# A new order of ScalarE's work in a step of the attention stage

## The chip, the cores and the metric

The kernel runs on one core of one Trainium2 chip. The metric is the device time of one execution in microseconds. Three runs of the kernel before are shown, and one more execution was profiled.

## What is computed

One layer of a hybrid backbone: a modulated RMS norm, one input projection, four mixers side by side, and one output projection. The change lies in the stage that computes mixer A (attention) and, beside it, the scan of mixer D. Mixer A for the 4096 latent tokens, a grid of 64 x 64, 4 heads of 64 channels, is softmax attention over an 8 x 16 window of neighbours (local keys, with a learned bias) and all 512 cached context keys at once:

```python
s_lat = jnp.einsum('bhrqd,bhrikd->bhrqik', qg, kg).astype(jnp.float32)
s_lat = jnp.where(col_ok[:, None, :], s_lat + bias.astype(jnp.float32), -jnp.inf)
s_ctx = jnp.einsum('bhrqd,bhcd->bhrqc', qg, ck).astype(jnp.float32)
s_all = jnp.concatenate([s_lat.reshape(b, h, rows, GRID_W, n_lat), s_ctx], axis=-1)
p = jax.nn.softmax(s_all, axis=-1).astype(v.dtype)
o = (jnp.einsum('bhrqik,bhrikd->bhrqd', p_lat, vg)
     + jnp.einsum('bhrqc,bhcd->bhrqd', p[..., n_lat:], cv))
```

The 256 prompt tokens attend to each other without a window. Mixer D is a chunked linear recurrence in two directions, whose chunk products are spread over the same tiles.

## The kernel before

The program runs stage after stage: modulation, two projection stages over 34 token tiles, the attention and scan stage, a Fourier stage, an output stage. Each engine has its own written-out order of work, and semaphores tie the orders together; no scheduler moves anything.

In the attention stage (`attention_scan_stage`) a tile is 8 x 16 queries on 128 partitions. 32 grid tiles in 8 blocks of four and then two prompt tiles follow one another (`query_tiles`); blocks 2 to 5 run inside a hardware loop. A unit is one head of one tile; unit v of tile i and head h has the number 4i + h. Two sets of buffers alternate by head.

A step for a unit, by engine:

- TensorE (`turn`, `scores`, `values`): transposes the unit's probabilities, local keys first (L1241) and context keys after (L1246), into the banks `a_ps_t`; computes the scores of the unit two ahead (L1230 to L1233); multiplies the transposed probabilities with the values into `a_ps_o` (L1267). `a_ps_o` is one bank that all units share, so `values` for unit v waits until units up to v - 1 have been scaled and copied out of it (`pe.wait_ge(o_done, v + 1)`, with `o_done` starting at 1), as well as for both copies of the transposed probabilities (`t0_sb`, `t1_sb`). Behind the values of heads 0, 1 and 3 come the scan's products (L1276, L1284, L1295).
- VectorE: copies the local half of the transposed probabilities (L1390), finds the maximum of the scores of the unit two ahead (L1341 to L1349), and does its part of the scan (L1355, L1363, L1370).
- ScalarE: copies the context half of the transposed probabilities (L1205); takes the two exponentials of the unit two ahead, over the local keys (L1176, which waits for the maximum) and over the context keys (L1177, whose end releases the transposes); scales the step's output by the reciprocal of the sum into `a_o_sb` (L1187, `scale_out`). For head 0 the copy of the scan's output of the tile before (L1194, `copy_scan`) follows the copy of the probabilities; `values` of head 0 waits for it.
- GpSimd orders the queries and keeps the scan's states (L1115, L1132, L1136).
- SyncE issues all loads and stores: in the iteration of tile i it issues the loads of tile i + 1 (values, scan data), in three of four tiles a share of the next block's queries or keys, and then the store of tile i, which waits for all four scaled outputs of that tile. Loads of a later tile stand behind that store.

Of the kernel before, what the change touches and what calls it, by code (L numbers as in the profile page):

```python
# [20 lines left out]
ACT = mybir.ActivationFunctionType  # L21
# [14 lines left out]
NH = 4  # L36
# [20 lines left out]
N_WIN = WIN_KR * WIN_KC  # L57
# [786 lines left out]
def query_tiles(eng):  # L844

    block = lambda jb: 7 if jb == 0 else jb - 1
    for jb in range(2):  # L850
        for c in range(4):
            yield jb * 4 + c, jb, block(jb), c, jb % 2
    with eng.Fori(1, 3) as n:
        for s in range(2):
            for c in range(4):
                jb = n * 2 + s
                yield jb * 4 + c, jb, jb - 1, c, s
    for jb in range(6, 8):
        for c in range(4):
            yield jb * 4 + c, jb, block(jb), c, jb % 2  # L860
    for c in range(2):
        yield 32 + c, 8, None, c, 0


def attention_scan_stage(nc, io, keep):
# [18 lines left out]
    BLOCKS = ROWS // QB_R  # L884
    BQ = QB_R * GRID_W
    BK = WIN_KR * GRID_W
    LAST_STEP = STEPS - 1
    with stage(nc) as (ctx, new_sem):
# [15 lines left out]
        bias = sb("bias", [P, 3, NH, N_WIN])  # L904
        s_sb = two("s_sb", [P, WIN_P + PAST])
        p_t = two("p_t", [P, WIN_P + PAST])
        o_sb = two("o_sb", [P, W_GRP])
        max_c, max_w, neg_m, total, r_total = (sb(n, [P, 2]) for n in ("max_c", "max_w", "neg_m", "total", "r_total"))
        sums = sb("sums", [P, 2, 2])
# [40 lines left out]
        def next_tile(i, jb, b, c, kb):  # L950

            if b is None:
                return (i + 1, jb, None, c + 1, kb) if c == 0 else None
            if c < 3:
                return i + 1, jb, b, c + 1, kb
            if not isinstance(jb, int):
                return i + 1, jb + 1, b + 1, 0, 1 - kb
            if jb == BLOCKS - 1:
                return i + 1, jb + 1, None, 0, 1 - kb
            return i + 1, jb + 1, jb, 0, 1 - kb  # L960

        def units_ahead(tile, h):

            if h < 2:
                return tile, h + 2
            nxt = next_tile(*tile)
            return (nxt, h - 2) if nxt else (None, None)
# [189 lines left out]
        @block.scalar  # L1157
        def _(act):
            for z in range(2):
                act.dma_start(ck_f[z * HD:z * HD + HD, :, :], io["cache_k_t"]).then_inc(ck_in, 16)  # L1160
            for m in range(CC):
                act.dma_start(cv[:, m, :].rearrange("p (h d) -> p h d", h=NH), io["cache_v"][0, 0, :, m * P:(m + 1) * P, :].rearrange("h p d -> p h d")).then_inc(cv_in, 16)
            act.sem_inc(t1_sb, 1)
            act.sem_inc(o_done, 1)
            act.wait_ge(ck_in, 32)
            act.activation(ck_dup[:, :, :], ck_f[:, :, :], ACT.Copy).then_inc(ck_hi_done, 1)

            def exps(tile, h):
                i, jb, b, c, kb = tile
                p = h % 2  # L1170
                act.wait_ge(max_done, 4 * i + h + 1)
                if b is None:
                    act.activation(s_sb[p][:, 0:N_PROMPT], ps_c[p][:, 0:N_PROMPT], ACT.Exp, bias=neg_m[:, p:p + 1],
                                   accum_out=total[:, p:p + 1]).then_inc(exp_done, 1)
                else:
                    act.activation(s_sb[p][:, 0:N_WIN], s_sb[p][:, 0:N_WIN], ACT.Exp, bias=neg_m[:, p:p + 1], accum_out=sums[:, p, 0:1])  # L1176
                    act.activation(s_sb[p][:, WIN_P:], ps_c[p][:, :], ACT.Exp, bias=neg_m[:, p:p + 1],  # L1177
                                   accum_out=sums[:, p, 1:2]).then_inc(exp_done, 1)

            def scale_out(tile, h):  # L1180
                i, jb, b, c, kb = tile
                s = c % 2
                act.wait_ge(pv_done, 4 * i + h + 1)
                act.wait_ge(rsum_done, 4 * i + h + 1)
                if h == 0 and (not isinstance(i, int) or i > 1):
                    act.wait_ge(o_sent[s], (i - s) * 8)
                act.activation(o_sb[s][:, h * HD:(h + 1) * HD], ps_o[:, s * W_GRP + h * HD:s * W_GRP + (h + 1) * HD], ACT.Copy,  # L1187
                               scale=r_total[:, h % 2:h % 2 + 1]).then_inc(o_done, 1)

            def copy_scan(i, s):  # L1190
                act.wait_ge(od_mm, i + 1)
                if not isinstance(i, int) or i > 1:
                    act.wait_ge(od_sent[s], (i - s) * 16)
                act.activation(od_sb[s][:, :, :].rearrange("t d n -> t (d n)"), ps_g[:, :], ACT.Copy).then_inc(od_done, 1)  # L1194

            first = (0, 0, BLOCKS - 1, 0, 0)
            exps(first, 0)
            exps(first, 1)
            for tile in query_tiles(act):
                i, jb, b, c, kb = tile  # L1200
                for h in range(NH):
                    v = 4 * i + h
                    if b is not None:
                        act.wait_ge(t_done, 2 * v + 2)
                        act.activation(p_t[h % 2][:, WIN_P:], ps_t[1][:, :], ACT.Copy).then_inc(t1_sb, 1)  # L1205
                    if h == 0 and (not isinstance(i, int) or i):
                        copy_scan(i - 1, 1 - c % 2)
                    ahead_tile, ahead_h = units_ahead(tile, h)
                    if ahead_tile:
                        exps(ahead_tile, ahead_h)  # L1210
                    scale_out(tile, h)
            copy_scan(LAST_STEP, LAST_STEP % 2)

        @block.tensor
# [558 lines left out]
def build(nc, io):  # L1773

    with ExitStack() as ctx:
        sb = lambda name, shape: ctx.enter_context(nc.sbuf_tensor(name, shape, F32))
        keep = {"ident": sb("ident", [P, P]), "mod": sb("mod", [P, 2, K8, 2])}
        modulation_stage(nc, io, keep)
        projection_stage(nc, io, keep, 0)
        projection_stage(nc, io, keep, 1)  # L1780
        attention_scan_stage(nc, io, keep)
        fourier_stage(nc, io, keep)
        output_stage(nc, io, keep)
# [56 lines left out]
```

## Time and profile before

| | us |
|---|---|
| median of 3 runs (lowest, highest) | 2887.41 (2885.74, 2889.26) |
| profiled execution | 2884.65 |
| its span, first to last instruction | 2882.9 |
| attention stage, first value matmul of the first tile to that of the first prompt tile | 601.2 |

Names in the rows are those of the program with a letter for the stage, `a_` for the attention stage: `a_ps_t` transposed probabilities in PSUM, `a_p_t` the same in SBUF, `a_s_sb` scores and then probabilities, `a_neg_m` the negated maximum, `a_o_sb` scaled output, `a_od_sb` scan output, `a_kv` and `a_v_win` loads of a tile. PE is TensorE, DVE VectorE, ACT ScalarE, POOL GpSimd, SPq the queue of SyncE. A time in brackets at the end of a row is how long the engine had been idle, with what ended it.

### The profile page before, as it was taken

What the parts mean: (1) busy time and instruction counts of PE and PEld (TensorE: products, weight loads), DVE (VectorE), ACT (ScalarE), POOL (GpSimd) and SP (SyncE); (2) the same over time, 40 slices, a digit from 0 to 9 for tenths busy, and PEclk for the clock granted to TensorE, in tenths of its full rate; (3) what the DMA queues carried; (4) which work ended last, traced back from release to release, by engine and by line L of the source; (5) the groups of instructions that cost most, each with busy time, mean ns of one, the idle gap of its engine ahead of it and who ended that gap; (6) DMA issues with size and microseconds to landing.
All of it is one profiled execution on the core that took longest, in us unless ns stands there. A gap on an engine that the chain in (4) does not pass through costs nothing. (4 is left out here: it accounts for less than half of the span.)

```text
span 2882.9 us, 53072 instructions
## 1 busy us (share of the span) xinstructions
PE 2549.0 (88%) x18772; PEld 2050.2 (71%) x18772; DVE 1261.2 (44%) x2644; ACT 971.1 (34%) x1991; POOL 795.0 (28%) x1273
## 2 busy tenths in 40 slices
PE   3899999999999689999999577888888754899999
PEld 1688888888888578888888456666666622688887
DVE  2534434343443243333333145665666511666665
ACT  2444444444444332222222134544545411211110
POOL 2223333332333200000000134434444300444442
PEclk8999999999999889999999789999999978899999
DMA  7433333333333342222222488876777599666664
GB/s 286 139 108 113 116 121 102 117 120 106 115 115 104 112 168 100 95 95 95 95 95 88 108 175 182 180 163 157 167 164 167 122 282 245 219 205 206 206 205 143
DMA packets 286657, 425.19 MB, mean 147 GB/s; under 512 B 45045, under 2 KB 203029, under 8 KB 282795
## 3 DMA queue, kind: packets, MB, share of 16 engines
q1 hardware_dynamic: 273132, 389.25, 47.3%
q10 hardware_dynamic: 12831, 32.85, 3.3%
q8 instruction: 93, 1.52, 0.2%
q0 software_dynamic: 544, 1.09, 0.2%
q14 instruction: 57, 0.47, 0.1%
HBM read 288.74 MB, written 134.34 MB: 147 GB/s over the span
## 5 line engine op out<-in xcount | busy, mean ns | idle before, releaser
L258 PE MATMUL p_ps_m<-p_w_hi,p_h_hi 128*128 128x512 f32 x1904 | 771.1, 405 | 20.3 <-DVE p_h_lo L768 19.5
L259 PE MATMUL p_ps_m<-p_w_lo,p_h_hi 128*128 128x512 f32 x1904 | 750.7, 394 | 0.0
L260 PE MATMUL p_ps_m<-p_w_hi,p_h_lo 128*128 128x512 f32 x1904 | 749.1, 393 | 0.0
L258 PEld LDWEIGHTS p_ps_m<-p_w_hi,p_h_hi 128*128 128x128 f32 x1904 | 359.2, 189 | 99.5 <-issue 20.3
L260 PEld LDWEIGHTS p_ps_m<-p_w_hi,p_h_lo 128*128 128x128 f32 x1904 | 358.8, 188 | 80.5
L259 PEld LDWEIGHTS p_ps_m<-p_w_lo,p_h_hi 128*128 128x128 f32 x1904 | 359.5, 189 | 72.6
L258 PE MATMUL o_ps_y<-o_w_hi,o_y_hi 128*128 128x512 f32 x544 | 218.4, 401 | 9.7 <-DVE o_y_lo L1744 9.7
L259 PE MATMUL o_ps_y<-o_w_lo,o_y_hi 128*128 128x512 f32 x544 | 218.2, 401 | 0.0
L260 PE MATMUL o_ps_y<-o_w_hi,o_y_lo 128*128 128x512 f32 x544 | 214.5, 394 | 0.0
L1267 PE MATMUL a_ps_o<-a_v_win,a_p_t 128*64 128x64 f32 x2112 | 94.2, 230 | 100.8 <-DMA a_kv<-s_kv 39.8
L1267 PEld LDWEIGHTS a_ps_o<-a_v_win,a_p_t 128*64 128x64 f32 x2112 | 77.1, 140 | 138.6 <-issue 89.9
L501 POOL TENSOR_TENSOR p_ve<-p_ss,p_eps 128x1 f32<-128x1 f32 x68 | 12.8, 189 | 563.6 <-ACT p_xr L565 563.6
L759 DVE TENSOR_TENSOR p_xt<-p_xt,p_ps_r 128x1024 f32<-128x1024 f32 x68 | 82.7, 1216 | 193.3 <-PE p_ps_r L668 193.3
L1176 ACT ACTIVATE a_s_sb<-a_s_sb,a_neg_m 128x480 f32<-128x480 f32 x128 | 89.0, 696 | 227.2 <-DVE a_neg_m L1349 227.2
L541 POOL TENSOR_TENSOR p_la<-p_la,p_cum 128x512 f32<-128x512 f32 x34 | 43.8, 1287 | 426.8 <-ACT p_cum L578 426.8
L762 DVE TENSOR_SCALAR p_xt<-p_xt,mod 128x128 f32<-128x128 f32 x544 | 146.0, 344 | 2.5
L258 PEld LDWEIGHTS o_ps_y<-o_w_hi,o_y_hi 128*128 128x128 f32 x544 | 102.9, 189 | 35.2 <-issue 10.0
L768 DVE TENSOR_TENSOR p_h_lo<-p_xt,p_h_hi 128x1024 fp32r<-128x1024 f32 x68 | 83.3, 1226 | 98.7 <-ACT p_h_hi L570 98.7
L1670 ACT ACTIVATE o_y_hi<-o_ps_t 128x512 fp32r<-128x512 f32 x68 | 36.9, 594 | 258.9 <-PE o_ps_t L1699 258.9
L1132 POOL TENSOR_TENSOR a_kv<-a_s_at,a_ones 64x256 f32<-64x256 f32 x68 | 49.2, 724 | 258.4 <-DMA a_kv<-s_kv 129.5
L260 PEld LDWEIGHTS o_ps_y<-o_w_hi,o_y_lo 128*128 128x128 f32 x544 | 102.8, 189 | 24.5
L259 PEld LDWEIGHTS o_ps_y<-o_w_lo,o_y_hi 128*128 128x128 f32 x544 | 103.0, 189 | 22.3
(202 smaller groups left out, 4469.7 us busy)
## 6 DMA issues: line engine op xcount, KB each, us to landing
p_xr<-in_x_sample SPq DMA_DIRECT2D x64, 512.0 KB, 3.9
p_xt<-in_x_sample_t SPq DMA_DIRECT2D x64, 512.0 KB, 4.6
a_scan<-s_scan SPq DMA_DIRECT2D x68, 258.0 KB, 5.6
s_scan<-p_w_raw SPq DMA_DIRECT2D x136, 128.0 KB, 2.4
a_kv<-s_kv SPq DMA_DIRECT2D x68, 256.0 KB, 6.3
a_v_win<-s_p SPq DMA_DIRECT2D x132, 128.0 KB
o_x<-in_x_sample SPq DMA_DIRECT2D x32, 512.0 KB, 4.9
out_y_sample<-o_y ACTq DMA_DIRECT2D x32, 512.0 KB, 4.4
```

The costliest lines, as they stand in the source:

```text
L258: pe.matmul(out, left_hi(k), right_hi(k), start=(k == 0), stop=False)
L259: pe.matmul(out, left_hi(k), right_lo(k), start=False, stop=False)
L260: last = pe.matmul(out, left_lo(k), right_hi(k), start=False, stop=(k == K8 - 1))
L501: pool.tensor_tensor(ve[s][:, :], ss[s][:, :], eps[:, 0:1], ALU.add).then_inc(ve_done, 1)
L541: pool.tensor_tensor(la[:, :, :], la[:, :, :], cum[:, :, :], ALU.subtract).then_inc(la_done, 1)
L759: dve.tensor_tensor(xt[s][:, :, :], xt[s][:, :, :], ps_r[:, s, :].unsqueeze(1).broadcast_to([P, K8, P]), ALU.mult).then_inc(normed, 1)
L762: last = dve.tensor_scalar(xt[s][:, k, :], xt[s][:, k, :], keep["mod"][:, 1, k, j:j + 1], keep["mod"][:, 0, k, j:j + 1], ALU.mult, ALU.add)
L768: dve.tensor_tensor(h_lo[s][:, :, :], xt[s][:, :, :], h_hi[s][:, :, :], ALU.subtract).then_inc(lo_done, 1)
L1132: pool.tensor_tensor(kv[d][s][here(d), c, W_GRP:], state[here(d), :], ones[here(d), 0:2, :].rearrange("k a b -> k (a b)"), ALU.mult).then_ ...
L1176: act.activation(s_sb[p][:, 0:N_WIN], s_sb[p][:, 0:N_WIN], ACT.Exp, bias=neg_m[:, p:p + 1], accum_out=sums[:, p, 0:1])
L1267: last = pe.matmul(ps_o[z * HD:z * HD + HD, at:at + HD], p_t[p][:, m * P + z * HD:m * P + z * HD + HD], val, start=(n == 0), stop=(n == le ...
L1670: act.activation(y_hi[s][:, 4 * b:4 * b + 4, :], ps_t[b][:, :, :], ACT.Copy).then_inc(hi_done, 1)
```

## The change

ScalarE's step gets a new order. The pair of exponentials (`exps`) is split: `exp_window` over the local keys keeps its place two units ahead and its wait for the maximum, `exp_context` over the context keys moves one step later and is then one unit ahead. The scaled output moves one step later too: in the step of unit v it is the output of unit v - 1. The step is then copy, context exponential of v + 1, scaled output of v - 1, (for head 0 the scan copy,) local-key exponential of v + 2. The other engines' code is the same.

```diff
-            def exps(tile, h):
+            def exp_window(tile, h):
                 act.wait_ge(max_done, 4 * i + h + 1)
+                if b is not None:
+                    act.activation(s_sb[p][:, 0:N_WIN], s_sb[p][:, 0:N_WIN], ACT.Exp, bias=neg_m[:, p:p + 1], accum_out=sums[:, p, 0:1])
+
+            def exp_context(tile, h):
...
                     if b is not None:
                         act.wait_ge(t_done, 2 * v + 2)
                         act.activation(p_t[h % 2][:, WIN_P:], ps_t[1][:, :], ACT.Copy).then_inc(t1_sb, 1)
+                    next_one, next_h = unit_after(tile, h)
+                    if next_one:
+                        exp_context(next_one, next_h)
+                    if not isinstance(i, int) or v:
+                        scale_out(*unit_before(tile, h))
                     if h == 0 and (not isinstance(i, int) or i):
                         copy_scan(i - 1, 1 - c % 2)
                     ahead_tile, ahead_h = units_ahead(tile, h)
                     if ahead_tile:
-                        exps(ahead_tile, ahead_h)
-                    scale_out(tile, h)
+                        exp_window(ahead_tile, ahead_h)
+            scale_out((LAST_STEP, BLOCKS, None, 1, 0), NH - 1)
             copy_scan(LAST_STEP, LAST_STEP % 2)
```

`unit_before` and `unit_after` name the unit before and after in that count. ScalarE, step of head 2 of the first tile and the copy that opens the next step, before; `a_s_sb0` holds heads 0 and 2, `a_s_sb1` heads 1 and 3:

```order
L1205 ACTIVATE a_p_t0<-a_ps_t1 128x512
L1176 ACTIVATE a_s_sb0,a_sums<-a_s_sb0,a_neg_m 128x480
L1177 ACTIVATE a_s_sb0,a_sums<-a_ps_c0,a_neg_m 128x512
L1187 ACTIVATE a_o_sb0<-a_ps_o,a_r_total 128x64
L1205 ACTIVATE a_p_t1<-a_ps_t1 128x512
```

The same place now:

```order
L1220 ACTIVATE a_p_t0<-a_ps_t1 128x512
L1191 ACTIVATE a_s_sb1,a_sums<-a_ps_c1,a_neg_m 128x512
L1201 ACTIVATE a_o_sb0<-a_ps_o,a_r_total 128x64
L1182 ACTIVATE a_s_sb0,a_sums<-a_s_sb0,a_neg_m 128x480
L1220 ACTIVATE a_p_t1<-a_ps_t1 128x512
```

The context exponential is that of the other head (buffer 1), and between a copy and the next copy the local-key exponential now stands last instead of first. ScalarE, step of head 0 of the second tile, before:

```order
L1205 ACTIVATE a_p_t0<-a_ps_t1 128x512
L1194 ACTIVATE a_od_sb0<-a_ps_g 128x512
L1176 ACTIVATE a_s_sb0,a_sums<-a_s_sb0,a_neg_m 128x480
L1177 ACTIVATE a_s_sb0,a_sums<-a_ps_c0,a_neg_m 128x512
L1187 ACTIVATE a_o_sb1<-a_ps_o,a_r_total 128x64
```

And now:

```order
L1220 ACTIVATE a_p_t0<-a_ps_t1 128x512
L1191 ACTIVATE a_s_sb1,a_sums<-a_ps_c1,a_neg_m 128x512
L1201 ACTIVATE a_o_sb0<-a_ps_o,a_r_total 128x64
L1208 ACTIVATE a_od_sb0<-a_ps_g 128x512
L1182 ACTIVATE a_s_sb0,a_sums<-a_s_sb0,a_neg_m 128x480
```

The scaled output in this step goes to `a_o_sb0`, the first tile's buffer: it is the last head of the tile before, and the scan copy stands behind it and the context exponential.

## Rows read from the trace of the kernel before

**Rows 1.** The page's head: the span.

```profile
span 2882.9 us, 53072 instructions
```

**Rows 2.** Busy time by engine, attention stage; after POOL: granted clock, DMA share, GB/s.

```profile
core 0: us, PE busy (x) PEld busy (x) DVE busy (x) ACT busy (x) POOL busy (x), PEclk, DMA share, GB/s
1677.50:2278.70 601.20, 504.55 (x8692) 409.26 (x8692) 365.50 (x1014) 297.97 (x791) 253.16 (x452) 0.97 0.74 167
```

**Rows 3.** Waits of TensorE in that stretch: us, times, longest.

```profile
PE a_ps_o L1267 <- DMA a_kv<-s_kv: 39.8, 16, 8.0
PE a_ps_o L1267 <- ACT a_p_t L1205: 30.0, 33, 1.0
PE a_ps_o L1267 <- DVE a_p_t L1390: 15.9, 28, 0.8
PE a_ps_o L1267 <- ACT a_od_sb L1194: 7.9, 15, 1.0
```

**Rows 4.** Timeline of TensorE, one tile: start, duration, instruction, idle before.

```profile
2204.16 0.69 PE L1267 MATMUL a_ps_o<-a_v_win,a_p_t 128*64 128x64 f32 x16
...
2208.18 0.69 PE L1267 MATMUL a_ps_o<-a_v_win,a_p_t 128*64 128x64 f32 x16 [0.96 <-ACT a_p_t L1205]
...
2210.19 0.65 PE L1241 MATMUL a_ps_t<-ident,a_s_sb 128*128 128x128 f32 x4
...
2212.51 0.69 PE L1267 MATMUL a_ps_o<-a_v_win,a_p_t 128*64 128x64 f32 x16 [0.34 <-ACT a_od_sb L1194]
...
2214.67 0.66 PE L1241 MATMUL a_ps_t<-ident,a_s_sb 128*128 128x128 f32 x4
...
2217.16 0.69 PE L1267 MATMUL a_ps_o<-a_v_win,a_p_t 128*64 128x64 f32 x16 [0.52 <-DVE a_p_t L1390]
...
2219.32 0.66 PE L1241 MATMUL a_ps_t<-ident,a_s_sb 128*128 128x128 f32 x4
...
2221.24 0.69 PE L1267 MATMUL a_ps_o<-a_v_win,a_p_t 128*64 128x64 f32 x16
...
2222.32 0.66 PE L1241 MATMUL a_ps_t<-ident,a_s_sb 128*128 128x128 f32 x4
```

**Rows 5.** Timeline of ScalarE around the start of that tile.

```profile
2205.89 0.70 ACT L1176 ACTIVATE a_s_sb<-a_s_sb,a_neg_m 128x480 f32<-128x480 f32 x1 [1.91 <-DVE a_neg_m L1349]
...
2206.59 0.67 ACT L1177 ACTIVATE a_s_sb<-a_ps_c,a_neg_m 128x512 f32<-128x512 f32 x1
...
2207.25 0.30 ACT L1187 ACTIVATE a_o_sb<-a_ps_o,a_r_total 128x64 f32<-128x64 f32 x1
2207.44 0.59 ACT L1205 ACTIVATE a_p_t<-a_ps_t 128x512 f32<-128x512 f32 x1
...
2210.23 0.30 ACT L1187 ACTIVATE a_o_sb<-a_ps_o,a_r_total 128x64 f32<-128x64 f32 x1
2211.32 0.60 ACT L1205 ACTIVATE a_p_t<-a_ps_t 128x512 f32<-128x512 f32 x1 [0.79 <-PE a_ps_t L1246]
2211.81 0.59 ACT L1194 ACTIVATE a_od_sb<-a_ps_g 128x512 f32<-128x512 f32 x1
```

**Rows 6.** Timeline: a key load, a scaled output, two first uses of loads.

```profile
1937.01 1.29 SPq L977 DMA_DIRECT2D a_k_dup<-s_qk_hi  x2
...
1942.90 0.30 ACT L1187 ACTIVATE a_o_sb<-a_ps_o,a_r_total 128x64 f32<-128x64 f32 x1
...
1967.28 1.53 POOL L1132 TENSOR_TENSOR a_kv<-a_s_at,a_ones 64x256 f32<-64x256 f32 x2 [8.95 <-DMA a_kv<-s_kv]
...
2228.27 1.53 POOL L1132 TENSOR_TENSOR a_kv<-a_s_at,a_ones 64x256 f32<-64x256 f32 x2 [6.04 <-issue]
```

**Rows 7.** TensorE's values around a long load wait; engines in two stretches, as rows 2.

```profile
1716.61 1.07 PE L1267 MATMUL a_ps_o<-a_v_win,a_p_t 128*64 128x64 f32 x16 [3.38 <-DMA a_kv<-s_kv]
...
1722.82 0.69 PE L1267 MATMUL a_ps_o<-a_v_win,a_p_t 128*64 128x64 f32 x16 [0.58 <-DVE a_p_t L1390]
...
1716.70:1720.11 3.41, 3.41 (x62) 3.29 (x64) 0.00 (x0) 0.31 (x1) 3.26 (x7) 0.50 0.38 128
...
2190.56:2208.18 17.62, 15.25 (x273) 12.33 (x273) 11.56 (x33) 9.39 (x25) 7.49 (x14) 1.00 0.73 175
```

More of the change, by code:

```diff
@@ L960, in next_tile, with unit_before, unit_after @@
             return i + 1, jb + 1, jb, 0, 1 - kb
+        def unit_before(tile, h):
+            i, jb, b, c, kb = tile
+            return (tile, h - 1) if h else ((i - 1, jb, b, (c + 3) % 4, kb), NH - 1)
+        def unit_after(tile, h):
+            return (tile, h + 1) if h + 1 < NH else (next_tile(*tile), 0)
         def units_ahead(tile, h):
@@ L1171, in exps @@
                 act.wait_ge(max_done, 4 * i + h + 1)
+                if b is not None:
+                    act.activation(s_sb[p][:, 0:N_WIN], s_sb[p][:, 0:N_WIN], ACT.Exp, bias=neg_m[:, p:p + 1], accum_out=sums[:, p, 0:1])
+            def exp_context(tile, h):
+                i, jb, b, c, kb = tile
+                p = h % 2
                 if b is None:
@@ L1175, in exps @@
                 else:
-                    act.activation(s_sb[p][:, 0:N_WIN], s_sb[p][:, 0:N_WIN], ACT.Exp, bias=neg_m[:, p:p + 1], accum_out=sums[:, p, 0:1])
                     act.activation(s_sb[p][:, WIN_P:], ps_c[p][:, :], ACT.Exp, bias=neg_m[:, p:p + 1],
@@ L1196, in _ @@
             first = (0, 0, BLOCKS - 1, 0, 0)
-            exps(first, 0)
-            exps(first, 1)
+            exp_window(first, 0)
+            exp_context(first, 0)
+            exp_window(first, 1)
             for tile in query_tiles(act):
```

## The prediction

> **What bounds the kernel now.** The change touches the attention stage alone, so I read that stage. The span is 2882.9 us [rows 1]; the stage's 32 grid tiles and two prompt tiles take 601.2 us of it from the first value matmul to the first of the prompt, with TensorE busy 504.55 us, ScalarE 297.97 us and the DMA engines 0.74 [rows 2]. No engine is full: the stage is a chain that passes between engines. The table of TensorE's waits says where it breaks [rows 3]: always ahead of the value matmuls, 39.8 us for the tile's loads (16 times, of which 8.0 us at the start), 30.0 us for ScalarE's copy of the transposed context probabilities, 15.9 us for VectorE's copy, 7.9 us for the scan copy. ScalarE's own long wait for the maximum lies off that chain: what counts is when it releases a value matmul.
>
> A unit is one head of a tile. Its step on TensorE is: transposes, score matmuls of the unit two ahead, value matmuls, and for heads 0, 1 and 3 a scan product. One undisturbed tile is in [rows 4]. With value starts at 2208.18 (head 3 of the tile before), 2212.51, 2217.16 and 2221.24, the intervals are 4.33 us from head 3 to head 0, 4.65 from 0 to 1, 4.08 from 1 to 2; from 2 to 3 it is 2208.18 - 2204.16 = 4.02. Together 17.08 us is the floor of a tile. 32 of them would be 547 us; of the 54 us above that, most is load waits, the slow matmuls behind them, and a few stops for instructions.
>
> **The change part by part.** *1. The same copies, one new link.* Nothing is added: six ScalarE forms keep their counts. But the value matmuls of unit v wait not only for the copy of unit v; they also wait until the scaled output of unit v-1 has left the shared bank. Before, that output was scaled a step earlier, long ago. Now it stands behind the copy of v and the context exponential of v+1. So the release of the value matmuls moves from the copy's end to the scaled output's end. I work it out from [rows 5]: the copy starts 1.13 us after the transposes start (2211.32 - 2210.19), the next instruction 0.49 after it (2211.81 - 2211.32), the exponential and its accumulator read take 0.66 (2207.25 - 2206.59), the scaled output 0.30, and TensorE starts 0.15 after a release (copy end 2207.44 + 0.59 = 2208.03, values 2208.18). From transposes to values: 1.13 + 0.49 + 0.66 + 0.30 + 0.15 = 2.73 us. The score matmuls that hide this end sooner: in the undisturbed step values start 1.92 us after the transposes (2221.24 - 2219.32).
>
> *2. Interval by interval.* From values to the next transposes it is 2.16 us with a scan product (2212.51 to 2214.67), 1.08 without, 2.01 behind head 3 [rows 4].
> - Head 1 to 2: 2.16 + 2.73 = 4.89 against 4.08, +0.81; on 32 tiles **+25.9**.
> - Head 2 to 3: 1.08 + 2.73 = 3.81 against 4.02, -0.21. Here the old order did cost: the copy stood behind two exponentials that waited for a maximum, which is the 30.0 us in the waits. The copy leaves that queue, but the same exponential and scaled output now follow it on the way to the values. 31 times: **-6.5**.
> - Head 0 to 1: 2.16 + 2.73 = 4.89 against 4.65. VectorE's copy already holds these values, by 0.57 us on average (15.9 us, 28 times) and up to 0.8 [rows 3], so each interval grows by 0 to 0.24; I take 0.1: **+3**, bounds 0 and 8.
> - Head 3 to 0: the copy of the scan output stands last: 2.01 + 1.13 + 0.49 + 0.66 + 0.20 (step from scaled output to the next instruction, 2207.25 to 2207.44) + 0.59 + 0.11 = 5.19 against 4.33, +0.86. 31 times: **+26.7**.
>
> *3. The exponential that goes last.* The local-key exponential waits for its maximum and now blocks only the next copy. In [rows 5] it starts at 2205.89; the values of its step start at 2204.16 [rows 4], so its transposes at 2204.16 - 1.92 = 2202.24, 3.65 us before, and it takes 0.70. The next copy is due 3.81 + 1.13 = 4.94 us after those transposes. It is covered by 4.94 - 4.35 = 0.6 us, so I cost it at nothing; if VectorE fell behind by more than that, each excess would enter every step.
>
> *4. Loads.* SyncE issues the loads for the tile after next only behind the store of a tile, which waits for all its scaled outputs. The last of these moves from the tile's own last step into the next tile's first. From the first values of a tile to that output's end it was 4.65 + 4.08 + 4.02 + 2.35 = 15.1 us (2.35: values at 2208.18, scaled output ends 2210.53); now it is 4.89 + 4.89 + 3.81 + 2.01 + 1.13 + 0.49 + 0.66 + 0.30 = 18.2. The loads start 3.1 us later against the tile that frees the buffers. They are needed two tiles on, and two tiles grow by 2 x (0.81 - 0.21 + 0.1 + 0.86) = 3.1 us. So at equal transfer time the load waits stay what they are. But transfer time is not fixed [rows 6]. From the scaled output's end at 1943.20 to the use at 1967.28 it took 24.1 us, with a block's key loads issued at 1937.01 still ahead; from 2210.53 to 2228.27 at most 17.7, with none ahead. That surplus of 6.4 us is a queue, and a longer tile drains it by 1.6 us a tile. Of the load waits, 39.8 - 8.0 = 31.8 us in 15 places, about 7.5 would be the scan copy's wait anyhow, so 24 can vanish: I take half, **-12**, bounds -24 and 0.
>
> *5. Half-clock stretches.* Behind a load wait of 3.38 us the granted clock was 0.50, the lower level of 1.2 GHz, and the interval 6.21 us instead of 4.65 [rows 7]. The stage's mean granted clock is 0.97 [rows 2], so at most 0.03 x 601 = 18 us hang on it. Shorter load waits give some back: **-5**, bounds -18 and 0. The gaps that the change adds are 0.8 us each; in the trace a gap of 0.96 leaves the clock at 1.00 [rows 4, 7].
>
> Inside the loop over middle blocks, a release that is followed by another check of a semaphore may cost up to 0.1 us more a unit: 64 units, bounds 0 and +6; I take 0, since no row shows that pair.
>
> The sum is 25.9 - 6.5 + 3 + 26.7 - 12 - 5 = **+32 us**. The profiled execution took 2884.65 us (span 2882.9 and 1.75 around it), which gives 2916.7; the median of the runs, 2887.41, is 2.8 us higher, so I predict **2919 us**. With the bounds the sum lies between 25.9 - 6.5 + 26.7 - 24 - 18 = +4 (2891) and 25.9 - 6.5 + 8 + 26.7 + 6 = +60 (2947).
>
> **The rivals.** *The loads swallow it.* If the stage is paced by transfers and not by TensorE's chain, all 24 + 18 us come back: +4, 2891 us. For it: DMA share 0.74 and 15 load waits. Against: 17 of 32 tiles show no load wait, and the tile of [rows 4] runs at 17.08.
>
> *Faster, because the copy no longer queues behind a maximum.* The place is the values of head 3; the price is the 30.0 us of [rows 3]; 2887.4 - 30 = 2857 us. It decides in favour if the scaled output of v-1 is out before the score matmuls of v+2 end, that is within 1.92 us of the transposes. By the rows it is out after 2.58. The wait would have to be absent, and the code has it.
>
> *The clock falls.* TensorE now pauses in every unit. If that made half of the stage run at the lower level, each step would lose about the 1.56 us of [rows 7]: 16 tiles x 4 x 1.56 = 100 us, 3018 us. Against it: the steps with a 0.96 us wait run at 1.00. The Trainium skill, TensorE: Matmul & The Clock Gate (section A second HAM failure mode), tells of a kernel whose frequent small idles between matmul groups made the clock swing; no run here shows that yet, and the row with the 0.96 us wait speaks against it.
>
> *Later still.* The queue does not drain and the later issue meets more stores: beyond 2944.
>
> **How the numbers follow.** Forecast 2898 to 2944: 0.82. Loads swallow it: 0.06. Faster: 0.03. Clock: 0.04. Later still: 0.05. The likeliest gives 2919. The range of 2898 to 2944 leaves out 0.18. About 0.2% (5.8 us) is what a measurement of this kernel tells from no change: faster by more has the third case, 0.03; within it falls about half of the first rival and the edge of the forecast, 0.04; slower 0.93.
>
> **What would show it.** Right: TensorE's wait for ScalarE before values moves from the copy to the scaled output and rises from 30 us to about 100 (128 units x 0.8); values follow transposes by 2.73 us in heads 1, 2 and 3 and 3.18 in head 0; head 2 to 3 falls to 3.8 us and head 1 to 2 rises to 4.9; a floor tile takes 18.8 us; load waits fall. Wrong: values still 1.9 us behind the transposes (the scaled output is not waited for), load waits that grow, or a granted clock below 0.95 in the stage.

## The result and the profile after

The changed kernel takes **2918.61 us** (median of 4 runs, 2916.27 to 2923.16) against 2886.57 us (4 runs of the kernel before, 2885.67 to 2889.26): a ratio of 1.011 with a 95% interval of 1.0094 to 1.0126. That is 32 us slower; the forecast was 2919. The profiled run of after took 2916.27 us.

The page of after, its head and its busy time by engine:

```profile
span 2914.6 us, 53069 instructions
...
PE 2550.8 (88%) x18772; PEld 2052.0 (70%) x18772; DVE 1262.9 (43%) x2644; ACT 973.9 (33%) x1991; POOL 794.3 (27%) x1273
```

The attention stage, from the first value matmul of the first tile to that of the first prompt tile, the view of [rows 2]; the columns are length, busy time (count) of each engine, granted clock, DMA share, GB/s:

```profile
core 0: us, PE busy (x) PEld busy (x) DVE busy (x) ACT busy (x) POOL busy (x), PEclk, DMA share, GB/s
1677.82:2314.66 636.84, 504.39 (x8692) 409.66 (x8693) 367.46 (x1014) 301.42 (x793) 253.04 (x452) 0.97 0.70 157
```

The stage grew from 601.2 to 636.84 us, by 35.6. TensorE did the same work in the same time (504.55 before, 504.39 now) at the same mean granted clock, so all 35.6 us are idle time of TensorE, and the DMA engines were less loaded (0.74 to 0.70). The span grew by only 31.6 us, because the Fourier stage, which the change doesn't touch, ran 4 us faster in this execution: 106.9 us against 111.2 by the trace. The other kernels of this study, with an equal Fourier stage, show 107.8 to 113.5 us there, so I count those 4 us as chance; no run tests it.

What TensorE waits for in that stretch, the view of [rows 3] (total us, times, longest):

```profile
PE a_ps_o L1287 <- ACT a_o_sb L1201: 69.6, 92, 1.2
PE a_ps_o L1287 <- DMA a_kv<-s_kv: 32.7, 9, 8.1
PE a_ps_o L1287 <- ACT a_od_sb L1208: 31.4, 23, 1.6
...
PE a_ps_o L1287 <- DVE a_p_t L1410: 3.1, 4, 0.9
```

L1287 are the value matmuls. The wait for ScalarE's copy of probabilities (30.0 us, 33 times, in [rows 3]) is gone. In its place stands the scaled output `a_o_sb`, 69.6 us in 92 places, and in most steps of head 0 the scan copy `a_od_sb`, which is now queued behind that output: 31.4 us instead of 7.9. Together that is 101 us in 115 of 128 units. VectorE's copy, 15.9 us before, is almost never last any more, and the load waits fell from 39.8 to 32.7. One more item is not in the rows: stops of TensorE that the profile puts to no other instruction ("issue") fell from 11.0 us to 3.7. Inside the stage the account then closes: 69.6 for the output, 23.5 more for the scan copy, and less by 30.0 for the copy, 12.8 for VectorE's copy, 7.2 for loads and 7.3 for those stops, in all 35.8 us.

TensorE through one undisturbed tile of after, the view of [rows 4] (start, duration, instruction, idle time before and what ended it):

```profile
2279.06 0.69 PE L1287 MATMUL a_ps_o<-a_v_win,a_p_t 128*64 128x64 f32 x16 [1.21 <-ACT a_od_sb L1208]
...
2284.07 0.69 PE L1287 MATMUL a_ps_o<-a_v_win,a_p_t 128*64 128x64 f32 x16 [0.88 <-ACT a_o_sb L1201]
...
2286.24 0.66 PE L1261 MATMUL a_ps_t<-ident,a_s_sb 128*128 128x128 f32 x4
...
2288.93 0.69 PE L1287 MATMUL a_ps_o<-a_v_win,a_p_t 128*64 128x64 f32 x16 [0.72 <-ACT a_o_sb L1201]
...
2292.71 0.69 PE L1287 MATMUL a_ps_o<-a_v_win,a_p_t 128*64 128x64 f32 x16 [0.72 <-ACT a_o_sb L1201]
...
2297.91 0.75 PE L1287 MATMUL a_ps_o<-a_v_win,a_p_t 128*64 128x64 f32 x15 [1.21 <-ACT a_od_sb L1208]
```

The starts are those of heads 0 to 3 and of head 0 of the next tile; their differences are 5.01 us from head 0 to 1, 4.86 from 1 to 2, 3.78 from 2 to 3 and 5.20 from 3 to 0, 18.85 in all against 17.08 before. The tile of [rows 4] stopped for 0.34 to 0.96 us ahead of three heads and ran one through; this one stops ahead of each head, for 0.72 to 1.21 us.

ScalarE in the step of head 2 in that tile and the copy that opens the next step, the view of [rows 5]:

```profile
2287.36 0.60 ACT L1220 ACTIVATE a_p_t<-a_ps_t 128x512 f32<-128x512 f32 x1 [1.46 <-PE a_ps_t L1266]
2287.86 0.68 ACT L1191 ACTIVATE a_s_sb<-a_ps_c,a_neg_m 128x512 f32<-128x512 f32 x1
2288.43 0.20 ACT L1191 ACTIVATION_READ_ACCUMULATOR a_s_sb<-a_ps_c,a_neg_m 128x1 f32 x1
2288.52 0.31 ACT L1201 ACTIVATE a_o_sb<-a_ps_o,a_r_total 128x64 f32<-128x64 f32 x1
...
2289.87 0.70 ACT L1182 ACTIVATE a_s_sb<-a_s_sb,a_neg_m 128x480 f32<-128x480 f32 x1 [1.03 <-DVE a_neg_m L1369]
...
2291.14 0.60 ACT L1220 ACTIVATE a_p_t<-a_ps_t 128x512 f32<-128x512 f32 x1 [0.49 <-PE a_ps_t L1266]
```

This is the price of the new link, in one place. The copy starts 1.12 us after the transposes (2287.36 - 2286.24), the context exponential 0.50 later, its accumulator read and the exponential together take 0.66 until the scaled output starts (2288.52 - 2287.86), that one takes 0.31, and 0.10 after its end TensorE starts the values at 2288.93: 2.69 us after the transposes, where 1.92 were enough before. The local-key exponential in the last place costs nothing: it starts 1.03 us after ScalarE went idle, because the maximum is late, and the next copy still waits 0.49 us for TensorE, not for it.

### The profile page after: what moved, and what is told of

Same layout as the page of the kernel before. It is cut to its first block and busy times, and to the rows that moved or that the text cites. A ratio compares the mean times of both kernels' runs of the same rounds, so it can differ in the third digit from the quotient of the medians.

```text
span 2914.6 us, 53069 instructions
## 1 busy us (share of the span) xinstructions
PE 2550.8 (88%) x18772; PEld 2052.0 (70%) x18772; DVE 1262.9 (43%) x2644; ACT 973.9 (33%) x1991; POOL 794.3 (27%) x1273
## 5 line engine op out<-in xcount | busy, mean ns | idle before, releaser
L1287 PE MATMUL a_ps_o<-a_v_win,a_p_t 128*64 128x64 f32 x2112 | 94.6, 231 | 143.8 <-ACT a_o_sb L1201 69.6
L1287 PEld LDWEIGHTS a_ps_o<-a_v_win,a_p_t 128*64 128x64 f32 x2112 | 79.1, 141 | 182.1 <-issue 134.0
L501 POOL TENSOR_TENSOR p_ve<-p_ss,p_eps 128x1 f32<-128x1 f32 x68 | 12.8, 189 | 562.9 <-ACT p_xr L565 562.9
L1220 ACT ACTIVATE a_p_t<-a_ps_t 128x512 f32<-128x512 f32 x128 | 76.4, 597 | 214.9 <-PE a_ps_t L1266 214.9
L1361 DVE TENSOR_REDUCE a_max_c<-a_ps_c 128x1 f32<-128x512 f32 x128 | 88.2, 689 | 79.2 <-PE a_ps_c L1253 79.2
```

The lines of the kernel that those rows point to most:

```text
L1287: last = pe.matmul(ps_o[z * HD:z * HD + HD, at:at + HD], p_t[p][:, m * P + z * HD:m * P + z * HD + HD], val, start=(n == 0), stop=(n == le ...
L1361: dve.tensor_reduce(max_c[:, p:p + 1], ps_c[p][:, :], AX.X, ALU.max).then_inc(maxc_done, 1)
```

## The experiments

All kernels were timed in three rounds beside the kernel before on the same chip; the ratios are to that. The medians of the kernel before lie between 2886.0 and 2891.7 us in those rounds, so a difference of a few us between two kernels timed on different chips says little; their ratios are the better measure. Intervals are those between the first value matmuls of successive heads, as in the prediction. In the profiled executions their sums over the 32 grid tiles are (us; "half" is the time in the stage at a granted clock of half speed, of the clock records):

| kernel | 0 to 1 | 1 to 2 | 2 to 3 | 3 to 0 | stage | half |
|---|---|---|---|---|---|---|
| before | 172.5 | 130.3 | 127.5 | 171.0 | 601.2 | 39.2 |
| after | 172.5 | 155.8 | 120.9 | 187.7 | 636.8 | 39.6 |
| own output early (e1) | 173.5 | 130.1 | 102.2 | 180.5 | 586.4 | 60.1 |
| before, small loads (e5) | 157.7 | 130.1 | 127.5 | 154.0 | 569.3 | 22.8 |
| after, small loads (e6) | 163.6 | 155.5 | 120.8 | 178.3 | 618.2 | 20.2 |
| after, loads first (e7) | 164.5 | 155.5 | 121.7 | 175.7 | 617.4 | 15.3 |
| before, loads first (e10) | 160.9 | 130.1 | 127.5 | 163.7 | 582.2 | 30.4 |

### What stands ahead of the deferred output

The theory: the price is the context exponential between the copy of v and the scaled output of v - 1. Rivals: the output is late by a whole step whatever stands ahead of it, or the context exponential itself is too late for the transposes. First experiment, in after, the two swapped:

```diff
+                    if not isinstance(i, int) or v:
+                        scale_out(*unit_before(tile, h))
                     next_one, next_h = unit_after(tile, h)
                     if next_one:
                         exp_context(next_one, next_h)
-                    if not isinstance(i, int) or v:
-                        scale_out(*unit_before(tile, h))
```

> The changed kernel with two instructions swapped: the scaled output of v-1 ahead of the context exponential of v+1. Theory (the context exponential stands between the copy and the release of the shared bank): values follow the transposes by 1.13 + 0.49 + 0.30 + 0.15 = 2.07 us instead of 2.71, so head 1 to 2 takes 4.2 us (changed kernel 4.86), head 2 to 3 3.2 (3.78), head 0 to 1 4.65 to 4.7 (VectorE holds it again), head 3 to 0 stays 5.2; a floor tile 17.2 against 18.9, and a total of 2885 to 2905 us, as load waits come back with the shorter tile. Rival one (the price is that a tile's store, and the loads behind it, come a step later): the output is still a step late, so 2910 us or more. Rival two (the transposes wait for the later context exponential): no gain, about 2918 us.

Measured: 2897.12 us, ratio 1.0041 (1.0027 to 1.0054), some 21 us less than after. TensorE's waits, and its value matmuls of head 3 of one tile and of heads 0 to 3 of the next, undisturbed:

```profile
PE a_ps_o L1287 <- DMA a_kv<-s_kv: 59.2, 17, 8.5
PE a_ps_o L1287 <- ACT a_od_sb L1208: 20.1, 15, 1.7
...
PE a_ps_o L1287 <- ACT a_o_sb L1201: 1.1, 2, 0.6
```

```profile
2139.49 0.69 PE L1287 MATMUL a_ps_o<-a_v_win,a_p_t 128*64 128x64 f32 x16
...
2144.69 0.69 PE L1287 MATMUL a_ps_o<-a_v_win,a_p_t 128*64 128x64 f32 x16 [1.21 <-ACT a_od_sb L1208]
...
2149.50 0.69 PE L1287 MATMUL a_ps_o<-a_v_win,a_p_t 128*64 128x64 f32 x16 [0.66 <-DVE a_p_t L1410]
...
2153.69 0.69 PE L1287 MATMUL a_ps_o<-a_v_win,a_p_t 128*64 128x64 f32 x16
...
2156.87 0.69 PE L1287 MATMUL a_ps_o<-a_v_win,a_p_t 128*64 128x64 f32 x16
```

The interval from head 1 to 2 is 4.19 us (2153.69 - 2149.50) and from 2 to 3 it is 3.18 (2156.87 - 2153.69): each 0.6 to 0.7 shorter than in after, one context exponential with its read. The wait for the scaled output falls from 69.6 to 1.1 us although it is still the output of the unit before and still behind the copy. So the exponential ahead of it is the price, and the late context exponential is none. The interval from head 3 to 0 stays at 5.20 us (2144.69 - 2139.49), as in after: there the swap leaves the exponential ahead of the scan copy, which these values wait for. The transfers take part of the gain: with shorter tiles the load waits rise to 59.2 us.

Then each half of the change alone. The scaled output a step later, both exponentials two ahead as before, behind it:

```diff
             exp_window(first, 1)
+            exp_context(first, 1)
...
-                    next_one, next_h = unit_after(tile, h)
-                    if next_one:
-                        exp_context(next_one, next_h)
                     if not isinstance(i, int) or v:
                         scale_out(*unit_before(tile, h))
...
                         exp_window(ahead_tile, ahead_h)
+                        exp_context(ahead_tile, ahead_h)
```

> From the kernel before, one part of the change alone: the scaled output goes a step later (copy of v, scaled output of v-1, then both exponentials of v+2). Theory: only 0.49 us comes between the copy's start and the scaled output, so head 1 to 2 takes 4.2 us (before 4.08), head 2 to 3 4.0 as before (the copy still waits behind both exponentials), head 3 to 0 4.5 (4.33); the total lies between 2886 and 2900 us. Rival one (late store and loads): near the changed kernel, 2910 us or more. Rival two (late context exponential): as before, 2887.

Measured: 2899.86 us, ratio 1.0043 (1.0026 to 1.006); 4.19 us from head 1 to 2. TensorE's waits, and its value matmuls of heads 2, 3 and 0:

```profile
PE a_ps_o L1286 <- DMA a_kv<-s_kv: 51.8, 18, 8.1
PE a_ps_o L1286 <- ACT a_o_sb L1201: 25.8, 35, 0.8
```

```profile
2143.60 0.69 PE L1286 MATMUL a_ps_o<-a_v_win,a_p_t 128*64 128x64 f32 x16
...
2147.45 0.69 PE L1286 MATMUL a_ps_o<-a_v_win,a_p_t 128*64 128x64 f32 x16 [0.80 <-ACT a_o_sb L1201]
...
2151.99 0.69 PE L1286 MATMUL a_ps_o<-a_v_win,a_p_t 128*64 128x64 f32 x16 [0.53 <-ACT a_od_sb L1208]
```

From head 3 to 0 it is 4.54 us (2151.99 - 2147.45) where after takes 5.20: with no exponential ahead of the scan copy, most of that term is gone too. From head 2 to 3 it is 3.85 and not the 4.0 expected; the output that stood between the exponentials and the copy, and kept the copy 0.19 us (2207.25 to 2207.44 in [rows 5]), now comes behind it.

And the context exponential a step later, the output in its own step:

```diff
+                    if h == 0 and (not isinstance(i, int) or i):
+                        copy_scan(i - 1, 1 - c % 2)
                     next_one, next_h = unit_after(tile, h)
                     if next_one:
                         exp_context(next_one, next_h)
-                    if not isinstance(i, int) or v:
-                        scale_out(*unit_before(tile, h))
-                    if h == 0 and (not isinstance(i, int) or i):
-                        copy_scan(i - 1, 1 - c % 2)
...
                         exp_window(ahead_tile, ahead_h)
-            scale_out((LAST_STEP, BLOCKS, None, 1, 0), NH - 1)
+                    scale_out(tile, h)
```

> The other part alone: the context exponential goes a step later, the scaled output stays that of the step's own unit, at its end (copy of v, scan copy, context exponential of v+1, local-key exponential of v+2, scaled output of v). Theory: the values wait for the copy alone; the copy stands behind one exponential instead of two, so head 2 to 3 takes 3.4 us (before 4.02, changed 3.78), head 1 to 2 4.08, head 3 to 0 4.33; a floor tile 16.5 against 17.1, and the total 2865 to 2885 us, as part of the gain goes into load waits. Rival two (late context exponential is the price): 2910 us or more. Rival one: 2887.

Measured: 2882.36 us, ratio 0.9984 (0.9974 to 0.9994); 4.07 us from head 1 to 2 and 3.35 from 2 to 3. TensorE's waits:

```profile
PE a_ps_o L1285 <- DMA a_kv<-s_kv: 51.6, 17, 8.2
PE a_ps_o L1285 <- DVE a_p_t L1408: 19.1, 30, 1.6
PE a_ps_o L1285 <- ACT a_p_t L1220: 9.6, 33, 0.3
```

Alone, the late output costs 0.43% and the late context exponential gains 0.16%: 0.27% together if they added up, where the change costs 1.1%. The rest is their meeting. Only with both moved does the exponential stand between the copy and the output that the values wait for. The late exponential alone does what the prediction's second rival hoped for: the wait for the copy falls from 30.0 to 9.6 us.

### A version that keeps the good half

If so, the late context exponential pays best with the output in its own step, ahead of the exponential that waits for a maximum. From the kernel just shown, two lines change places:

```diff
                     if next_one:
                         exp_context(next_one, next_h)
+                    scale_out(tile, h)
                     ahead_tile, ahead_h = units_ahead(tile, h)
                     if ahead_tile:
                         exp_window(ahead_tile, ahead_h)
-                    scale_out(tile, h)
```

> As the run with the context exponential alone, but the scaled output of the step's own unit goes ahead of the local-key exponential (copy of v, scan copy, context exponential of v+1, scaled output of v, local-key exponential of v+2). The output is ready at about 3.1 us after the transposes, the maximum at 3.65, so the scaled output fits in the idle time. Theory: head 2 to 3 takes 3.2 us, a tile's store leaves 0.9 us earlier than with the output last, total 2855 to 2880 us. Rival (the scaled output waits for its own values and holds up the local-key exponential): head 1 to 2 and 3 to 0 grow, total above 2887 us.

Measured: 2873.85 us, ratio 0.9954 (0.9941 to 0.9967), faster than both kernels. Its waits of TensorE and two value matmuls, of heads 2 and 3:

```profile
PE a_ps_o L1285 <- DMA a_kv<-s_kv: 49.9, 17, 8.5
...
PE a_ps_o L1285 <- ACT a_od_sb L1208: 7.2, 14, 0.7
```

```profile
2104.52 0.69 PE L1285 MATMUL a_ps_o<-a_v_win,a_p_t 128*64 128x64 f32 x16
2107.66 0.69 PE L1285 MATMUL a_ps_o<-a_v_win,a_p_t 128*64 128x64 f32 x16
```

Neither start has an idle time before it: 3.14 us from head 2 to 3 is what TensorE's own work takes. Of ScalarE the list keeps the scan copy and 0.8 us for two copies of probabilities. The chain gained 25.3 us there (127.5 to 102.2) and the stage 14.8; the rest went into head 3 to 0, where the load waits grew by 10 us.

### What the loads hide of the price

The four intervals of the prediction add up to 49.1 us, and 17 were to come back from shorter load waits and from the clock. To see the chain by itself, the key and query loads of later blocks were cut down, in before and in after alike:

```diff
                 tok, n = (N_GRID, N_PROMPT) if b is None else (key_at(b) * GRID_W, BK)
+                if not isinstance(jb, int) or jb > 1:
+                    n = GRID_W
```

(and the same two lines in `load_queries`). These two kernels leave out most of the keys and queries, so their attention output is that of older data.

> The kernel before, with the block-wide key and query loads shrunk: from the third block on each fetches 64 tokens instead of 960 keys or 512 queries (the rest of the buffers keeps older data, so the attention output is computed on other keys and queries; the number of transfers and all waits stay). Theory on the load waits (they are a queue behind the block's key and query loads): nearly all later load waits go, every tile's loads land within 17.3 to 18.5 us of the scaled output, and the total falls by 20 to 33 us to 2855 to 2867. Rival (they come from the late start and the time of the tile's own loads): waits and total stay, 2885 to 2890.

> The changed kernel with the same shrunk key and query loads. Theory: with no queue to drain, the change costs its full chain price, 32 tiles x (18.9 - 17.3) = about 50 us against the kernel before with shrunk loads, so 2900 to 2915 us; the difference of 32 us between the two whole kernels is that price less the load waits given back. Rival (the load waits do not answer to the tile's length): the difference stays at 32 us, 2885 to 2900.

Measured: 2851.91 us for before with small loads, ratio 0.9861 (0.9844 to 0.9877), and 2905.02 us for after, ratio 1.0047 (1.003 to 1.0064). The difference is 53.1 us, and in the stage 48.95 (569.28 to 618.23). TensorE's waits, first before and then after:

```profile
PE a_ps_o L1271 <- ACT a_p_t L1209: 30.5, 33, 1.0
...
PE a_ps_o L1271 <- DMA a_kv<-s_kv: 16.6, 5, 7.9
PE a_ps_o L1271 <- ACT a_od_sb L1198: 14.0, 26, 0.7
```

```profile
PE a_ps_o L1291 <- ACT a_o_sb L1205: 70.0, 93, 1.2
PE a_ps_o L1291 <- ACT a_od_sb L1212: 40.1, 29, 1.6
PE a_ps_o L1291 <- DMA a_kv<-s_kv: 14.2, 3, 7.5
```

With the loads nearly out of the way in both (16.6 and 14.2 us, of which some 8 at the start), the four sums of the table differ by +5.9, +25.4, -6.7 and +24.3, in all +48.9. So the price of the order is 49 us in the stage, and in the kernels as they are 13 of them are hidden: with the whole loads the kernel before loses 31.9 us of the stage, after only 18.6. By the waits inside the stage, about 5 of the 13 are load waits that a longer tile has less of, 6 are the stops put to "issue" (11.0 us in before and 3.7 in after, with small loads 4.4 and 3.3), and the rest is mostly the scan copy's. Why those stops are fewer in after stays open. The small loads alone gave 38 us, more than the 20 to 33 I expected, 31.9 of it in the stage.

### Whether the later issue of the loads costs anything

The prediction costed the 3.1 us by which the loads are issued later at nothing. In after, the loads for the tile after next were issued ahead of the store that waits for the late output:

```diff
+                later = next_tile(*nxt) if nxt else None
+                if later:
+                    sp.wait_ge(pv_done, 4 * i + 4)
+                    sp.wait_ge(od_mm, i + 1)
+                    load_values(later[0], later[2], later[3])
+                    load_scan(later[0], later[3] % 2)
                 sp.wait_ge(o_done, 4 * i + 5)
```

(the second tile's loads go ahead of the loop, and the old place of the loads, at the head of an iteration, is removed).

> The changed kernel with SyncE's order changed: the loads for the tile after next are issued when the tile's value matmuls and scan product are done, ahead of its store, and so no longer behind the scaled output. They start about 3 us earlier. Theory: the load waits of the changed kernel (32.7 us, of which 8.1 at the start) fall to below 15 us in all, the intervals 4.86, 4.86 and 3.78 stay, and the total is 2895 to 2912 us: the late store is the small part of the price. Rival one (late store and loads are the price): back to about 2887 us.

Measured: 2901.76 us, ratio 1.0034 (1.0023 to 1.0045), 17 us less than after, inside what was expected; by the two ratios it is some 22 us. Its waits of TensorE:

```profile
PE a_ps_o L1291 <- ACT a_o_sb L1205: 72.8, 96, 1.2
PE a_ps_o L1291 <- ACT a_od_sb L1212: 45.0, 31, 3.0
PE a_ps_o L1291 <- DMA a_kv<-s_kv: 8.4, 1, 8.4
```

This looks as if half the price lay in late loads. It doesn't follow: the edit may help any order. So the same edit in the kernel before:

> The kernel before, with the loads for the tile after next issued ahead of the store of a tile, as in the run that did this to the changed kernel (which went from 2918.6 to 2901.8 us, about 17 us less, and the same edit took 17 us from the order with each output scaled in its own step, 2873.9 to 2856.8). Theory A: the changed kernel paid nothing for its 3.1 us later issue (the loads are due later by as much), and the 17 us are a gain that any order has: this kernel then falls by 12 to 22 us, to 2865 to 2875, and the price of the new order between kernels with early loads stays 28 to 37 us. Theory B: the 17 us were the price of the later issue: this kernel then stays within 6 us of 2887 and the price of the order with early loads is about 15 us. In both the intervals between values stay 4.86, 4.07 and 4.0 us in undisturbed tiles, and the load waits fall from 39.8 to under 20 us.

Measured: 2860.33 us, ratio 0.9906 (0.9888 to 0.9925). Its waits of TensorE:

```profile
PE a_ps_o L1271 <- ACT a_p_t L1209: 30.1, 33, 1.0
PE a_ps_o L1271 <- ACT a_od_sb L1198: 28.9, 29, 3.4
...
PE a_ps_o L1271 <- DMA a_kv<-s_kv: 11.0, 2, 8.3
```

The kernel before gains 26 us, more than the 12 to 22 expected. By the ratios it gains 27 us and after 22, which their intervals don't tell apart, and in the stage 19.0 and 19.4. So what after gains is what any order gains, and the runs show no price of the late issue; my first reading of the run on after alone would have been wrong. Between the two kernels with early loads lie 35.2 us of the stage (582.21 to 617.43), and 35.6 between those without. That these are so near each other is partly chance, for other waits now hide a part of the 49 us. The loads are nearly out of the way in both, but the scan copy of the kernel before waits 28.9 us instead of 7.9, and the interval from head 3 to 0 grows by 12.0 us only (163.7 to 175.7) where its chain is worth 24.

Last, the early loads with the best order of ScalarE, and in a further kernel the store of the scan output, too, moved to the head of an iteration:

```diff
+                if not isinstance(i, int) or i:
+                    sp.wait_ge(od_done, i)
+                    for d in DIRS:
+                        sp.dma_start(io["od"][d, bass.ds(tile_of(d, i - 1) * P, P), :], od_sb[1 - c % 2][:, d, :]).then_inc(od_sent[1 - c % 2], 16)
                 if c < 3 and b is not None:
```

> The order that was faster than both kernels (copy of v, scan copy, context exponential of v+1, scaled output of v, local-key exponential of v+2), with SyncE's loads ahead of the store as well. In that order the floor of a tile is 16.2 us, and load waits are its largest item (49.9 us in 17 places). The loads start 1 to 2 us earlier. Theory: load waits fall by 10 to 20 us and the total to 2855 to 2866 us. Rival (the load waits are the queue behind the key loads, which an earlier issue only joins sooner): about 2873 us.

> The run with the own scaled output early and the loads first, with one more change of SyncE's order: the store of the scan's output goes to the head of a tile's iteration, ahead of the key loads and the loads. In the run without this, values of head 0 waited 42.5 us (30 times) for the scan copy, which itself waited for that store to land behind the loads. Theory: that wait falls to 10 to 15 us, load waits stay near 11 to 20, and the total is 2830 to 2848 us. Rival (the store lands late because the queue is full, wherever it is issued): about 2857 us.

Measured: 2856.77 us, ratio 0.9878 (0.986 to 0.9895), where expected; and 2853.14 us, ratio 0.9863 (0.9838 to 0.9889), slower than the 2830 to 2848 expected. TensorE's waits in the first and one row of its ScalarE, then the waits in the second:

```profile
PE a_ps_o L1289 <- ACT a_od_sb L1212: 42.5, 30, 3.6
...
PE a_ps_o L1289 <- DMA a_kv<-s_kv: 11.1, 2, 7.8
```

```profile
2169.66 0.60 ACT L1212 ACTIVATE a_od_sb<-a_ps_g 128x512 f32<-128x512 f32 x1 [1.65 <-DMA s_od<-a_od_sb]
```

```profile
PE a_ps_o L1289 <- DMA a_kv<-s_kv: 26.5, 10, 7.7
...
PE a_ps_o L1289 <- ACT a_od_sb L1212: 11.0, 20, 0.7
PE a_ps_o L1289 <- issue: 10.0, 7, 2.7
```

With early loads, the scan copy waits until its buffer has been stored, and that store stands behind the loads on the same queue: 42.5 us. Move the store ahead and the scan copy falls to 11.0, as expected, but the loads are late again, 11.1 to 26.5 us. In the stage nothing is left of it (568.94 and 568.96). I had taken the 42.5 us for a wait that could be removed. Of the 31.5 us by which it fell, 15.4 came back as waits for what stands next in that queue, some 10 as stops put to "issue" (4.7 to 14.6 us in the stage), and some 8 as slower matmuls: the time at half speed rose from 28.0 to 45.3 us. At 2853.14 us this is the fastest kernel that computes everything, 1.4% below before; its interval overlaps that of the one ahead of it, so the last edit may be worth nothing.

## Why the prediction was right, by its own steps

**1, the new link.** Right. From transposes to values the sum said 2.73 us, the row says 2.69, term by term 1.12, 0.50, 0.66, 0.31 and 0.10 against 1.13, 0.49, 0.66, 0.30 and 0.15. The swap of two blocks took the link away and with it the wait (69.6 to 1.1 us). The chain could be read from the trace of before, because every instruction in it was already there, only in other places.

**2, the intervals.** Right in the chain of all four, and in the sums of three; with small loads, where little hides them:

| interval | predicted us | after | predicted sum | measured sum, small loads | in the kernels as they are |
|---|---|---|---|---|---|
| 1 to 2 | 4.89 | 4.86 | +25.9 | +25.4 | +25.5 |
| 2 to 3 | 3.81 | 3.78 | -6.5 | -6.7 | -6.6 |
| 0 to 1 | 4.89 | 4.86 to 5.02 | +3 | +5.9 | 0.0 |
| 3 to 0 | 5.19 | 5.20 | +26.7 | +24.3 | +16.7 |

The term of head 0 to 1 is the one that was mis-sized, within its bounds of 0 and 8: with small loads twice as large as I took it, in the kernels as they are nothing. I let each interval grow by 0.1 us; with small loads in the loop it goes from 4.64 to 4.86. The kernel before loses 14.8 us in that interval to its loads (172.5 against 157.7), after only 8.9, and the difference cancels the term. Inside the loop the interval from 3 to 0 is 5.55 us, and was 4.68; outside it 5.20 and 4.33. The loop adds 0.35 in both, so the extra check that I bounded at 0 to 6 us costs nothing.

**3, the exponential that goes last.** Right. ScalarE's waits in the stage of after (total us, times, longest):

```profile
ACT a_p_t L1220 <- PE a_ps_t L1266: 213.5, 127, 11.4
ACT a_s_sb L1182 <- DVE a_neg_m L1369: 125.7, 125, 1.6
```

The exponential waits for its maximum 125 times, and yet 127 copies behind it still find themselves waiting for TensorE's transposes. It delays at most one of them.

**4, the loads.** Right in kind and near in size: -12 predicted. The load waits fell by 7.1 us, and the interval that holds them rose by 16.7 us where its chain is worth 24.3 to 26.7. From the end of the scaled output to the landing of the loads the mean fell from 20.8 to 19.5 us, and over 19.5 us it is in 12 tiles instead of 20: the queue drains as a longer tile lets it. The pair with early loads shows no price of the late issue (19.4 us gained in the stage of after, 19.0 in that of before). That it is exactly nothing, as I costed it, is not shown: what a longer tile gives back lies in the same waits.

**5, half clock.** Wrong by its whole small size: -5 predicted, 0 measured: 39.2 us at half speed in the stage of before, 39.6 in that of after, 0.97 in both. I had tied the clock to the load waits; they fell and it stayed. Why is open: it goes with the load waits from 15.3 us (after with early loads, 8.4 us of waits) to 71.5 us (the swapped blocks, 59.2 us of waits), but not between before and after. The row that I gave for the gap of 0.96 us ends where that gap ends (2208.18); the stretch behind it, 2208.18 to 2225.25, is at 1.00 as well, so the reading holds.

The misses are +3 that was 0, -5 that was 0, and 26.7 - 12 that was 16.7. They make the stage's price 35.6 where the sum said 32.1, and the Fourier stage's 4 us in this execution brought the span to +31.6. That the total came within a microsecond is partly luck; the chain's 49 us, of which a part is hidden, is not.

Of the **rivals**, the first came true in part: 13 of the 49 us were hidden where it wanted 42, and by the waits only about 5 of them are load waits. The copy no longer queues behind a maximum, as the faster case had it, but its condition failed: the output is out 2.59 us after the transposes, not within 1.92. The kernel with each output in its own step meets that condition, and there the gain is real, if only half as large in the total as on the chain. The clock did not fall. TensorE stops for 0.7 to 1.2 us in nearly every unit and the stage still runs at 0.97. The Trainium skill, TensorE: Matmul & The Clock Gate (section A second HAM failure mode), tells of a kernel whose frequent small idles between matmul groups made the clock swing; the traces of this pair show no such thing, at 0.97 with fewer and with more of them.

**What stays open.** Whether values need to wait for the scaled output at all. By the code it reads other columns of the shared bank than the values write. The Trainium skill, PSUM — Partial Sum Buffer (section PSUM bank collisions raise a hardware error), gives the reason for the wait: the guard goes by bank and quadrant, not by address. By the code a second bank for the values would make the wait needless. The stage's code has eight tiles of one bank each, all in use; neither a second bank nor the wait's removal was tried.

## What to carry to other kernels

On an engine that works in order, an instruction that releases a buffer is worth as much as everything that stands ahead of it: moving it "a step later, long before it is needed" puts all of that into the release, so list what is guarded by it before moving it, and put the work that nobody waits for behind it. Two edits that cost little alone can be dear together, when one puts an instruction between what the other made a chain; sum the order that results, not the parts. And an experiment on the changed kernel alone tells what an edit is worth there, not what the change cost: the same edit must be made in the kernel before.

## What the runs showed of the hardware that I had not expected

Waits for one queue's transfers trade with one another here. Cutting the key and query loads took 31.9 us out of the stage (601.2 to 569.3) though the load waits fell by 23.2 (39.8 to 16.6); time at half speed fell by 16.4 us with them (39.2 to 22.8), and half of that, 8.2 us, is my estimate of the rest. And a wait for one transfer on SyncE's queue, removed by moving it up, came back by half as a wait for the next (42.5 to 11.0 for the scan store, 11.1 to 26.5 for the loads).

The accumulator read is an instruction of its own on ScalarE, 0.20 us in the row above, and the instruction behind an exponential starts 0.66 us after it and not 0.50 as behind a copy.
